# Product-key layer with a first lot of one head and interleaved later queries; mixture weights stored in 16 KB runs

### What is the reference?

```python
def peer_ffn(xn, w_q, sub_keys, expert_u, expert_v):
    x2 = xn.reshape(t, d)
    qh = (x2 @ w_q).reshape(t, PEER_HEADS, 2, PEER_QDIM // 2)      # 8 heads, 2 x 128
    scores = jnp.einsum('thcd,hckd->thck', qh, sub_keys)           # 128 keys for each half
    sv, si = lax.top_k(scores, PEER_TOPK)                          # 16
    cand = sv[..., 0, :, None] + sv[..., 1, None, :]
    cv, ci = lax.top_k(cand.reshape(t, PEER_HEADS, 256), PEER_TOPK)
    i1 = jnp.take_along_axis(si[..., 0, :], ci // PEER_TOPK, axis=-1)
    i2 = jnp.take_along_axis(si[..., 1, :], ci % PEER_TOPK, axis=-1)
    experts = (i1 * PEER_NKEYS + i2).reshape(t, 128)
    gates = jax.nn.softmax(cv, axis=-1).reshape(t, 128)
    ...
    act = jax.nn.gelu(jnp.einsum('tkd,td->tk', expert_u[eb], xb))
    return jnp.einsum('tk,tkd->td', act * gb, expert_v[eb])

def grouped_expert_ffn(tok, expert, weight, w1, w3, w2):           # blocks of 128 rows
    ...
    def expert_block(args):
        xblk, e = args
        return (jax.nn.silu(xblk @ w1[e]) * (xblk @ w3[e])) @ w2[e]
    ...
```

### Which lines change?

The product-key layer is cut otherwise: the eight heads of the first tile go in five pieces of 1, 1, 2, 2 and 2 heads, those of the second tile in four of 2, so there are nine lots instead of eight. TensorE makes the queries and scores of heads 0 to 3 and the queries of head 4 before the sums; the queries of heads 5 to 7 and the scores of heads 4 to 7 are put between the first 21 sums, and ScalarE's moves of them between its gelus. The scores of the first three pieces have PSUM banks of their own. The first 24 picks use eight buffers, the later ones nine. ScalarE makes the exponents of the first two lots before it moves later queries. Apart from that, the mixture weights lie in HBM as one run of 16 KB for each partition and expert, where a partition's part was runs of 2 KB (w1, w3) or 4 KB (w2); sizes of transfers and their order stay. In the second hunk of the choice the sizes of operands follow the number of heads in the same way.

```diff
@@ -154,6 +154,10 @@
     def add(self, src, width):
 
         self.plan.append((src.rearrange("(k p) n -> p k n", p=P), src.shape[0] // P, width))
+
+    def add_block(self, src, k, width):
+
+        self.plan.append((src.rearrange("p (k n) -> p k n", k=k), k, width))
 
     def add_later(self, k, width):
 
@@ -1372,7 +1376,14 @@
     N = NT * PICKS
     BUFS = 9
     PHASES, SHIFT = 21, 12
-    chunks = [(a, c) for a in range(NT) for c in range(PARTS)]
+    pieces = [(0, 1), (1, 1), (2, 2), (4, 2), (6, 2)]
+    chunks = [(0, p) for p in range(5)] + [(1, h) for h in range(0, PH, 2)]
+    heads_of = lambda m: pieces[chunks[m][1]] if chunks[m][0] == 0 else (chunks[m][1], 2)
+    lot = lambda m: slice(chunks[m][0] * PICKS + heads_of(m)[0] * TOPK, chunks[m][0] * PICKS + sum(heads_of(m)) * TOPK)
+    starts = [lot(m).start for m in range(len(chunks))]
+    home = [t % (BUFS - 1) if t < 24 else (t - 25) % BUFS for t in range(N)]
+    uses = [home[:t].count(home[t]) for t in range(N)]
+    before = [max((u for u in range(t) if home[u] == home[t]), default=None) for t in range(N)]
     with Stage(S, "peer") as st:
         skT = st.sb("sub_keys_t", [P, 2 * PH, P])
         qT = st.sb("q_t", [P, 2 * PH, T])
@@ -1400,7 +1411,11 @@
         dotted, geared, diag_made, summed, taken = (st.sem(n) for n in ("dotted", "gelu_made", "diagonal_made", "pick_summed", "sum_taken"))
 
         def buffer(t):
-            return rows_of[:, t % BUFS, :] if t % BUFS < BUFS - 1 else old_x
+            return rows_of[:, home[t], :] if home[t] < BUFS - 1 else old_x
+
+        def score_bank(p, a):
+
+            return (2 * p if p < 2 else 6) + a
         u_rows = lambda t: buffer(t)[:, 0:D]
         v_rows = lambda t: buffer(t)[:, D:2 * D]
         with nc.Block() as block:
@@ -1412,43 +1427,54 @@
             @block.gpsimd
             def _(pool):
                 for t in range(N):
-                    if t % LOT == 0:
-                        pool.wait_ge(chosen, t // LOT + 1)
-                    if t >= BUFS:
-                        pool.wait_ge(summed, t - BUFS + 1)
-                    elif t == BUFS - 1:
-                        pool.wait_ge(q_made, 2 * PARTS)
+                    if t in starts:
+                        pool.wait_ge(chosen, starts.index(t) + 1)
+                    if before[t] is not None:
+                        pool.wait_ge(summed, before[t] + 1)
+                    else:
+                        pool.wait_ge(q_made, PH if home[t] == BUFS - 1 else 1)
                     nc.gpsimd.indirect_dma_start(buffer(t), None, S.dram["peer_uv"],
-                                                 bass.IndirectOffsetOnAxis(ap=experts[:, t:t + 1], axis=0)).then_inc(rows_in[t % BUFS], 16)
+                                                 bass.IndirectOffsetOnAxis(ap=experts[:, t:t + 1], axis=0)).then_inc(rows_in[home[t]], 16)
 
             @block.tensor
             def _(pe):
-                def queries(c):
-                    w = S.w.take(pe)
-                    for b in range(2):
-                        if c:
-                            pe.wait_ge(q_moved, 2 * (c - 1) + b + 1)
-                        for j in range(2):
-                            for k in range(KD):
-                                last = nc.tensor.matmul(S.ps[:, 4 + b, j * T:(j + 1) * T], w[:, k, (2 * b + j) * P:(2 * b + j + 1) * P], S.hT[:, k, :],
-                                                        start=(k == 0), stop=(k == KD - 1))
+                def query(h, j):
+
+                    if j == 0 and h % 2 == 0:
+                        weights[h // 2] = S.w.take(pe)
+                    if j == 0 and h >= 2:
+                        pe.wait_ge(q_moved, h - 1)
+                    w, r = weights[h // 2], 2 * (h % 2) + j
+                    for k in range(KD):
+                        last = nc.tensor.matmul(S.ps[:, 4 + h % 2, j * T:(j + 1) * T], w[:, k, r * P:(r + 1) * P], S.hT[:, k, :],
+                                                start=(k == 0), stop=(k == KD - 1))
+                    if j == 1:
                         last.then_inc(q_made, 1)
 
-                def score(c):
-                    if c == 0:
+                def score(p):
+                    h0, n = pieces[p]
+                    if p == 0:
                         pe.wait_ge(keys_in, 16)
-                    pe.wait_ge(q_moved, 2 * c + 2)
+                    pe.wait_ge(q_moved, h0 + n)
                     for a in range(NT):
-                        if c:
-                            pe.wait_ge(stored, 2 * (c - 1) + a + 1)
-                        for j in range(RA):
-                            last = nc.tensor.matmul(S.ps[:, 6 + a, j * P:(j + 1) * P], qT[:, RA * c + j, a * P:(a + 1) * P], skT[:, RA * c + j, :],
-                                                    start=True, stop=True)
+                        if p >= 3:
+                            pe.wait_ge(stored, 2 * (p - 1) + a + 1)
+                        for j in range(2 * n):
+                            last = nc.tensor.matmul(S.ps[:, score_bank(p, a), j * P:(j + 1) * P], qT[:, 2 * h0 + j, a * P:(a + 1) * P],
+                                                    skT[:, 2 * h0 + j, :], start=True, stop=True)
                         last.then_inc(scored, 1)
-                for c in range(PARTS):
-                    queries(c)
-                    score(c)
-                    S.w.free(pe, q_made, 2 * c + 2)
+                    if (h0 + n) % 2 == 0:
+                        S.w.free(pe, q_made, h0 + n)
+                weights = {}
+                for p in range(3):
+                    for h in range(pieces[p][0], sum(pieces[p])):
+                        query(h, 0)
+                        query(h, 1)
+                    score(p)
+                query(4, 0)
+                query(4, 1)
+                between = {1: (query, 5, 0), 3: (query, 5, 1), 7: (score, 3), 9: (query, 6, 0), 11: (query, 6, 1),
+                           14: (query, 7, 0), 16: (query, 7, 1), 20: (score, 4)}
                 for t in range(N):
                     a, i = divmod(t, PICKS)
                     pe.wait_ge(diag_made, t + 1)
@@ -1456,34 +1482,47 @@
                         last = nc.tensor.matmul(S.ps[:, 2 * a + c, :], diag[:, t % 4, :], v_rows(t)[:, c * BANK:(c + 1) * BANK],
                                                 start=(i == 0), stop=(i == PICKS - 1))
                     last.then_inc(summed, 1)
+                    if t in between:
+                        work, *what = between[t]
+                        work(*what)
 
             @block.scalar
             def _(act):
-                def move(c):
-                    for b in range(2):
-                        act.wait_ge(q_made, 2 * c + b + 1)
-                        act.activation(qT[:, RA * c + 2 * b:RA * c + 2 * b + 2, :].rearrange("p r t -> p (r t)"), S.ps[:, 4 + b, :],
-                                       ACT.Copy).then_inc(q_moved, 1)
+                def move(h):
+                    act.wait_ge(q_made, h + 1)
+                    act.activation(qT[:, 2 * h:2 * h + 2, :].rearrange("p r t -> p (r t)"), S.ps[:, 4 + h % 2, :],
+                                   ACT.Copy).then_inc(q_moved, 1)
+
+                def keep(p):
+                    h0, n = pieces[p]
                     for a in range(NT):
-                        act.wait_ge(scored, 2 * c + a + 1)
-                        act.activation(sc[:, a * 2 * PH + RA * c:a * 2 * PH + RA * (c + 1), :].rearrange("p r n -> p (r n)"), S.ps[:, 6 + a, :],
-                                       ACT.Copy).then_inc(stored, 1)
+                        act.wait_ge(scored, 2 * p + a + 1)
+                        rows = sc[:, a * 2 * PH + 2 * h0:a * 2 * PH + 2 * (h0 + n), :].rearrange("p r n -> p (r n)")
+                        act.activation(rows, S.ps[:, score_bank(p, a), 0:2 * n * P], ACT.Copy).then_inc(stored, 1)
 
                 def exponent(m):
                     act.wait_ge(shifted, m + 1)
-                    values = cv[:, HEADS * (m % 2):HEADS * (m % 2 + 1), :]
+                    values = cv[:, HEADS * (m % 2):HEADS * (m % 2) + heads_of(m)[1], :]
                     act.activation(values, values, ACT.Exp).then_inc(exped, 1)
-                move(0)
+                for p in range(2):
+                    move(p)
+                    keep(p)
                 exponent(0)
-                for c in range(1, PARTS):
-                    move(c)
                 exponent(1)
+                move(2)
+                move(3)
+                keep(2)
+                move(4)
+                between = {5: (move, 5), 9: (keep, 3), 13: (move, 6), 18: (move, 7), 22: (keep, 4)}
                 for t in range(N):
                     m, at = divmod(t, PHASES)
                     if at == SHIFT + 1 and m + 2 < len(chunks):
                         exponent(m + 2)
                     act.wait_ge(dotted, t + 1)
```

(73 more changed lines are left out.)

### Where does the old version spend its time?

One profiled execution on the slowest core, in us unless ns is written; L12 is line 12 of the kernel. 1 busy time (PEld: TensorE's weight loads), 2 busy tenths in 40 slices (PEclk: granted clock), 3 DMA queues, 4 the chain that ended last, 5 costly groups with the idle time before them and its releaser, 6 DMA issues. The chain is left out here.

```text
span 2800.7 us, 28953 instructions
## 1 busy us (share of the span) xinstructions
PE 2234.2 (80%) x11112; PEld 1599.7 (57%) x11112; DVE 1765.0 (63%) x2583; ACT 830.9 (30%) x1067; POOL 462.9 (17%) x400
## 2 busy tenths in 40 slices
PE   4879798888877777777787958999949656699995
PEld 3769786556222222223576737778739553577774
DVE  3645553427988855555544556888856464588885
ACT  1211101111111100001112226777720321477774
POOL 0013000002443333342010000101010140011100
PEclk9889899989999999999888969999979878799998
DMA  3750251437999999997650037999945602499995
GB/s 139 266 208 1 79 193 44 170 112 306 421 421 421 421 421 422 421 417 300 223 153 1 1 129 280 395 374 393 381 182 181 240 1 81 166 393 395 398 394 216
DMA packets 235020, 711.48 MB, mean 254 GB/s; under 512 B 20431, under 2 KB 24903, under 8 KB 201827
## 3 DMA queue, kind: packets, MB, share of 16 engines
q1 hardware_dynamic: 183940, 393.97, 38.7%
q0 software_dynamic: 48960, 312.50, 27.1%
q10 hardware_dynamic: 1984, 3.16, 0.4%
HBM read 686.45 MB, written 23.14 MB: 253 GB/s over the span
## 5 line engine op out<-in xcount | busy, mean ns | idle before, releaser
L131 DVE TENSOR_TENSOR moe_weight_parts<-weight_ring,moe_weight_parts 128x2048 fp32r<-128x2048 f32 x228 | 512.2, 2288 | 100.6 <-ACT moe_weight_parts L2248 100.6
L1456 PE MATMUL psum<-peer_uv_rows,peer_weight_diagonal 128*128 128x512 f32 x912 | 453.5, 621 | 120.4 <-DVE peer_weight_diagonal L1572 119.7
L2248 ACT ACTIVATE moe_weight_parts<-weight_ring 128x2048 fp32r<-128x2048 f32 x228 | 423.5, 1908 | 107.1 <-DMA weight_ring<-moe_w 106.1
L1456 PEld LDWEIGHTS psum<-peer_uv_rows,peer_weight_diagonal 128*128 128x128 f32 x912 | 155.7, 190 | 417.5 <-DVE peer_weight_diagonal L1572 305.7
L1580 DVE SCALAR_TENSOR_TENSOR peer_uv_rows<-peer_uv_rows,peer_x 128x1024 f32<-128x1024 f32 x228 | 279.4, 1226 | 148.1 <-DMA peer_uv_rows<-peer_uv,peer_index 146.1
L1421 POOL DMA_INDIRECT peer_uv_rows<-peer_uv,peer_index x228 | 231.6, 1016 | 466.1 <-PE psum L1456 326.8
L137 PE MATMUL psum<-moe_weight_parts,moe_block_x_parts 128*128 128x512 f32 x608 | 246.7, 406 | 25.5 <-DVE moe_weight_parts L131 20.6
L138 PE MATMUL psum<-moe_weight_parts,moe_block_x_parts 128*128 128x512 f32 x608 | 240.3, 395 | 0.0
L139 PE MATMUL psum<-moe_weight_parts,moe_block_x_parts 128*128 128x512 f32 x608 | 240.3, 395 | 0.0
L1486 ACT ACTIVATE peer_gelu<-peer_dots 128x1 f32<-128x1 f32 x256 | 51.9, 203 | 568.4 <-DVE peer_uv_rows L1580 505.3
L137 PEld LDWEIGHTS psum<-moe_weight_parts,moe_block_x_parts 128*128 128x128 f32 x608 | 115.9, 191 | 55.6 <-issue 33.3
(11 more groups left out here) (524 smaller groups left out, 3852.4 us busy)
## 6 DMA issues: line engine op xcount, KB each, us to landing
weight_ring<-moe_w SPq DMA_DIRECT2D x114, 2048.0 KB, 11.9
weight_ring<-ada_w SPq DMA_DIRECT2D x24, 2048.0 KB, 10.6
weight_ring<-w_in SPq DMA_DIRECT2D x17, 2048.0 KB, 9.6
moe_results<-moe_block_out POOLq DMA_DIRECT2D x38, 512.0 KB, 6.9
weight_ring<-hgrn_w_in SPq DMA_DIRECT2D x8, 2048.0 KB, 8.3
weight_ring<-nsa_w_in SPq DMA_DIRECT2D x5, 2048.0 KB, 10.6
weight_ring<-peer_wq SPq DMA_DIRECT2D x4, 2048.0 KB, 8.0
weight_ring<-w_out SPq DMA_DIRECT2D x2, 2048.0 KB, 7.8
```

The costliest lines, as they stand in the source:

```text
L131: return eng.tensor_tensor(out.bitcast(F32R), x, high, ALU.subtract)
L1456: last = nc.tensor.matmul(S.ps[:, 2 * a + c, :], diag[:, t % 4, :], v_rows(t)[:, c * BANK:(c + 1) * BANK], start=(i == 0), stop=(i == PICK ...
L2248: act.activation(half(m, h)[:, 0, :].bitcast(F32R), raw_half(m, h), ACT.Copy).then_inc(high_made, 1)
```

### What were the times without the change?

| | |
|---|---|
| median of three runs | 2810.18 us (2800.13, 2810.18, 2815.65) |
| the profiled execution | 2802.48 us, span 2800.7 us |
| TensorE matmul busy | 2234.2 us (80%) |
| VectorE / ScalarE / GpSimd busy | 1765.0 / 830.9 / 462.9 us |
| DMA | 711.48 MB, mean 254 GB/s |
| mean granted TensorE clock | 0.925 |

### Faster or slower?

The kernel now needs 1.7% less time.

The changed kernel takes 2761.68 us (2760.63 to 2766.15, four runs) against 2810.2 us (2800.13 to 2815.65, four runs); the ratio is 0.9834, with a 95% interval of 0.9814 to 0.9855, that is 41 to 52 us less. The two profiled executions lie 36.3 us apart in span (2800.7 and 2764.4 us): the one of before was 7.7 us faster than its median, the one of after 4.5 us slower than its own.

The account below looks back on a forecast made before the run. It took the first freed buffer plus a DMA-bound stream to limit the product-key layer, and DMA with TensorE close behind the mixture layers. 2810 - 17 (product-key) - 13 (mixture) = 2780 us, range 2756 to 2799.

Parts of the forecast that it names:

- 17 us from the product-key layer: Product-key layer: sums starting 29 us earlier, less some 12 us for slower release of buffers, give a net gain of 17 us.
- 13 from the mixture layers: Mixture layers: longer runs lift the DMA towards the gathers' 421 GB/s until TensorE binds; gain counted at 13 us.
- the cap of 20: Mixture layers: TensorE's idle time, 0.8 to 3.5 us in 60 over about 650 us of both, limits the gain.
- First gather near 625 us: Product-key layer: first lots of one head instead of two halve queries and choice, so gathers start near 625 us.
- First sum near 651, 29 us earlier: Product-key layer: the first sum waits for queries of five heads (41 us, to 648) instead of eight.
- 24 us of queries less 8 or 9 us that TensorE had spare: Product-key layer: three heads of queries enter 21 sums, where TensorE has 10.7 us spare in 64.
- the 12 of the forecast: Product-key layer: queries and some scores put between 21 sums slow the release of buffers, giving back some 12 us.
- its case of a slower kernel: 16 KB runs flow no faster and delay small gathers; inserted queries starve gathers by over 29 us: about 2825 us, slower 0.04.

### Why the direction held and the size was missed: 30 us forecast, 48 measured

The forecast was 2780 us, 17 us from the product-key layer and 13 from the mixture layers; the time is 2761.68 us. It lies in the range of 2756 to 2799, but both terms were mis-sized, in opposite directions: the traces give 10.9 us for the product-key layer and 27.9 for the mixture layers.

**Main cause of the outcome.** Most of the gain is the layout of the mixture weights. With it alone the kernel took 2772.17 us against 2805.41 (33 us, 21 to 42 by the interval), and in the traces the two mixture layers fell from 363.7 and 356.8 us to 349.2 and 346.1. The short runs held the DMA at 388 to 396 GB/s with its engines full; with 16 KB runs it moves 412 GB/s and TensorE is busy for 479.92 of 480 us. That the DMA itself delivers faster is shown by the pair with a third of TensorE's mixture work taken away, one run each: 423 to 426 GB/s and 330 to 334 us a layer with long runs, 382 to 391 GB/s and 357 to 365 us with short ones.

**The gain in the mixture layers was counted at 13 us and came to 27.9.** The step said that TensorE's idle time, 0.8 to 3.5 us in 60, caps the gain near 20 us, and counted 13 of them. That TensorE is the next limit is right. The two layers from first to last product, before and then after (length, then busy time of TensorE with the number of its products):

```profile
1685.80:2050.00 364.20, 346.98 (x1588) 281.08 (x1588) 291.90 (x166) 258.89 (x185) 31.73 (x34) 0.99 0.95 357
2416.00:2773.30 357.30, 345.65 (x1588) 280.12 (x1588) 291.80 (x166) 259.09 (x185) 31.66 (x34) 0.99 0.95 360
```

```profile
1675.50:2022.50 347.00, 342.02 (x1588) 279.37 (x1588) 291.81 (x166) 258.48 (x185) 26.00 (x34) 0.99 0.93 375
2391.60:2738.20 346.60, 341.91 (x1588) 279.51 (x1588) 291.92 (x166) 258.17 (x185) 25.68 (x34) 0.99 0.91 371
```

TensorE's idle time fell from 17.2 and 11.7 us to 5.0 and 4.7, that is by 19.2 us, close to the cap of 20. So leaving 7 us of it unused was one error, and nothing in the rows spoke for it. The other is that idle time was taken for the whole price of a wait: the same number of products also took 8.7 us less of busy time. A part of that is the clock. In the kernel before, TensorE waited 1.80 us up to 1874.8 us, and from 1876 to 1880 us its granted clock was 0.57, so mostly the lower of its two levels (1.2 and 2.4 GHz), and it made 12 products; the changed kernel made 23 in the same 4 us of its own trace, at 1.00. How the rest divides is not shown.

**The start of the product-key layer came as forecast.** First gather near 625 us: 627.0. First sum near 651, 29 us earlier: 651.2, 28.6 earlier in time and 27.7 from the first query product. That the first freed buffer matters and not the first gather is shown: with all queries put back before the first sum, gathers still began at 626.7 us, the first sum came at 677.2 and the layer took 711.9 us, as long as in the kernel before (710.7).

**What was given back was 16.8 us, not 12, and only in part for the reason named.** The step said that three heads of queries between 21 sums would slow the release of buffers by about 12 us. Its own terms, 24 us of queries less 8 or 9 us that TensorE had spare, leave 15 or more, and why 12 was taken it does not say. First to last sum grew by 16.8 us. One term was not in the sum at all. The weights of the next stage, three pieces of 2 MB, are fetched as ring slots come free. Before, the last of them was issued by 673 us, and the pieces filled time in which the gathers stood still for lack of buffers. Now the inserted queries free the slots between the sums, and from the first to the last sum the weights' queue moves 5.59 MB instead of 0.89, beside gathers that already fill the DMA. The whole layer in both kernels, in order before and after, queue by queue:

```profile
q0 software_dynamic: 35568, 259.01, 97.9%
q1 hardware_dynamic: 452, 0.89, 0.4%
```

```profile
q0 software_dynamic: 35828, 260.87, 96.2%
q1 hardware_dynamic: 2779, 5.59, 2.2%
```

These are packets, MB and share of the DMA engines, from 680 to 1317 us and from 651 to 1306 us. At the 421 GB/s of the stream 4.70 MB are 11.2 us. 1.86 MB more of gathers are left at the first sum, an estimate of 4.4 us: 1.05 MB is the ninth buffer, and the rest belongs to the eighth, which had not landed in full (7.59 MB of gathers had moved by 651 us). Together they are 15.6 of the 16.8 us.

Four traces of the new cut tell the two causes apart, by the time from the first to the last sum (637.6 us in the kernel before):

| us | weights' pieces outside the sums | pieces between the sums |
|---|---|---|
| queries outside the sums, or cut to an eighth | 640.2 (all queries first) | 650.6 (queries cut to an eighth) |
| full queries between the sums | 647.6 (pieces held back to the end) | 654.4 (the changed kernel) |

The inserted queries cost 7.4 us without the pieces and 3.8 with them, in place of the 12 of the forecast; the pieces cost 10.4 us with short queries and 6.8 with full ones. Both together are 14.2 us and less than the two apart, because they overlap: without the pieces the DMA ran at 319 GB/s from 651 to 715 us, since TensorE was full and freed buffers late. The comparison is not clean to the microsecond, as each value is from one trace, with all queries first 1.07 MB still moved in the weights' queue, and with short queries the scores stay between the sums. The remaining 2.6 us are the most that eight instead of nine buffers cost, as the kernel with all queries first has eight as well and moved 1.05 MB more of gathers behind its first sum than the kernel before.

**What the traces don't settle.** The medians differ by 48.5 us and the traces by 36.3. The stretches between the changed layers (last sum to first mixture product, and one mixture layer to the next) took between 363.0 and 371.8 us each in the five traces with three products and the weights fetched as slots come free, so a few us either way are spread there. Within one trace the old layout's two layers, which run the same program, differ by 6.9 us, the new layout's by 0.4 us in the changed kernel and by 3.1 with the layout alone; whether the rest comes from slower old layers in the other executions is not shown. The product-key part was not run alone: its share of the medians is only what is left beside the 33 us of the layout, about 15 us. The intervals of the two ratios just touch (0.9852 to 0.9926 with the layout alone, 0.9814 to 0.9855 with both), and the two profiled executions are equally long (span 2764.4 us), as the stretches between the layers were 13 us shorter in the one with the layout alone; that the product-key layer itself became 10.7 us shorter is read from their traces (710.5 and 699.8 us, from the first query product to the last sum).

The gathers of block rows and the stores of block results did get slower beside the long runs, as the forecast had feared for its case of a slower kernel. The tile moe_block_rows, from issue to landing, before and then after:

```profile
DMA to landing us min/median/max: 4.0/8.7/11.3
```

```profile
DMA to landing us min/median/max: 4.3/15.9/16.9
```

The stores' median went from 6.9 to 10.6 us. The gathers are issued a block ahead (346 us over 19 blocks are about 18 us), and TensorE's wait for them (13.0 us before, 13.2 after, two each) did not move. The Trainium skill, DMA: Bandwidth & Descriptors, Queues, rings and completion order, says that each DMA engine takes turns between its queues and empties a whole packet of one before it goes to the next. The trace agrees in direction, if its packets may be taken for those: with packets in the weights' queue that are six times as large, the median of a small gather rose by 7.2 us.

### What carries over to other kernels?

Where two limits lie within a few per cent of each other, count on the idle time of the second, over the whole stage, and expect somewhat more: here relieving the first gave back 19.2 us of idle time and 8.7 us of busy time, as the waits had also cost time behind them. In a stage that streams through a fixed set of buffers, ask when the first buffer is freed and not when the first transfer starts. And when an idle stretch of the DMA is to be closed, look at what else was using it: prefetches that were free there now compete with the stream.

### What did the runs show of the hardware?

Runs of 16 KB instead of 2 and 4 KB, in transfers of the same 2 MB, raised what full DMA engines deliver by about a tenth. In 240 us of the first mixture layer, before and then after (packets, MB, share of the engines):

```profile
q1 hardware_dynamic: 32776, 79.42, 88.1%
```

```profile
q1 hardware_dynamic: 5836, 84.89, 85.8%
```

The mean packet went from 2.4 to 14.5 KB and more bytes took less of the engines' time; with TensorE out of the way the rates were 382 to 391 and 423 to 426 GB/s. Gathers of 8 KB rows, issued by another engine and by index, streamed at 421 GB/s.

The Trainium skill, DMA: Bandwidth & Descriptors, Why small descriptors are slow (HBM only), names a fixed cost of about three cycles for each packet, beside one cycle for 32 bytes. From that cost alone an estimate is 67 cycles for 64 useful ones at 2 KB and 515 for 512 at 16 KB, a difference of 4%; the pair above differs by 8 to 12%, and the measurement decides.

The Trainium skill, DMA: Bandwidth & Descriptors, Where 436 GB/s comes from, puts the HBM side at about 358 GB/s for a core, half of what two cores of a stack share, and says that this side binds in transfers between HBM and SBUF. The gathers here ran at 421 GB/s from 740 to 1300 us with one core in use; the measurement decides.
